# Weights cast by VectorE, a third bank pair and DMA transposes in an encoder layer

## The edit

The key and value weights are loaded as 12 f32 pieces by SyncE's queue, between the first rows of x and before the constants, into buffers that are free then, and cast to bf16 by VectorE. In the first feed-forward tile the up steps take three bank pairs in turn, later ones two. Row blocks 0 to 4 of the feed-forward are loaded, and the first ones squared and normalised, earlier in the last tile of the second stage; blocks 3 and 4 go to buffers of their own. From row block 9 on, the transposition is a DMA from the normalised row into the columns, which VectorE then scales in place, two steps later in the period than before.

```diff
+GAP = 304
+HW = 544
+H0 = 16
+GD = 9
-            HB0 = sb2("HB_0", [128, 8, 514], BF16)
+            HB0 = sb2("HB_0", [128, 8, HW], BF16)
+            stg = [r[:] for r in xr] + [r[:] for r in gsv] + [
+                wbuf[1 + k][:].rearrange("p k n -> p (k n)").bitcast(F32)[:, h * 1024:(h + 1) * 1024] for k in range(4) for h in range(2)]
...
             def xbuf(kind, n):
+                if kind == 'f' and n in (3, 4):
+                    return gsv[n - 3]
...
             def hb_bank(P):
+                if P < 4:
+                    return banks[6 + P % 2]
                 return banks[4 + 2 * ((P + 1) % 2)]
+            def up_pair(K):
+                return pairs[K % 3 if K < STEPS else K % 2]
+            def up_free(K):
+                if K < STEPS:
+                    return K - 3
+                return K - 2
...  sync_prog
                 load_x(0)
-                e.dma_start(out=gcol[:], in_=gcols[:, :]).then_inc(d_gcol, 16)
+                for n in range(4):
+                    load_wk(n)
+                e.dma_start(out=gcol[:], in_=gcols[:, :]).then_inc(d_const, 16)
+                load_x(1)
+                for n in range(4):
+                    load_wv(n)
...
-                load_x(1)
+                load_x(2)
+                for n in range(4, 8):
+                    load_wv(n)
                 load_cs(0)
-                for q in range(2, NX):
+                for q in range(3, NX):
                     load_x(q)
...
+                def columns(g):
+                    t, c = divmod(g, 4)
+                    e.wait_ge(f_xn, g + 1)
+                    if c > 0:
+                        e.wait_ge(f_halo, 2 * t)
+                        e.wait_ge(f_up, STEPS * (t - 1))
+                    else:
+                        e.wait_ge(f_cp, t - 1)
+                        e.wait_ge(f_halo, 2 * t - 2)
+                    e.dma_start_transpose(out=hb_dst(g), in_=qxn[:]).then_inc(d_ht, 16)
...  preload (the end of the second stage)
-                    for g in range(3):
-                        load_x1('f', g)
...
-                    for g in range(3, FRONT0):
-                        load_x1('f', g)
-                    for g in (1, 7, 2, 8, 3, 9):
+                    for g in (1, 8, 3, 9):
                         load_up(g)
                     load_x1('f', FRONT0)
+                    e.wait_ge(f_xn, FRONT0)
+                    for g in (7, 2):
+                        load_up(g)
...  ahead of the last tile's load of SO1
+                        if j == NST - 1:
+                            e.wait_ge(p_o, 8 * NST)
+                            e.wait_ge(v_z, 4 * NST)
+                            for g in range(3):
+                                load_x1('f', g)
+                            for g in (3, 4):
+                                e.wait_ge(d_x1st[g % 4], 16 * (g // 4 + 1))
+                                e.dma_start(out=gsv[g - 3][:], in_=x1_scr[g * 128:(g + 1) * 128, :]).then_inc(d_xg, 16)
...  feed-forward, sync_prog
+                    if front_of(P) is not None and front_of(P) >= GD:
+                        columns(front_of(P))
...  tensor_prog, up
-                    if K >= 2:
-                        e.wait_ge(f_cv, 2 * (K - 2) + 2)
+                    if up_free(K) >= 0:
+                        e.wait_ge(f_cv, 2 * up_free(K) + 2)
...
-                            ins = e.matmul(pairs[K % 2][:, t * 512:t * 512 + 258], lhsT=...,
-                                           rhs=HB[j % 2][:, kb, t * 256:t * 256 + 258], ...)
+                            ins = e.matmul(up_pair(K)[:, t * 512:t * 512 + 258], lhsT=...,
+                                           rhs=HB[j % 2][:, kb, H0 - 1 + t * 256:H0 + 257 + t * 256], ...)
...
-                        if s == 5 + late(P) and front_of(P) is not None:
+                        if s == 5 + late(P) and front_of(P) is not None and front_of(P) < GD:
...  scalar_prog, last tile of the second stage
+                        if j == NST - 1 and t == 21:
+                            square2(0)
+                            square2(1)
+                        if j == NST - 1 and t == 23:
+                            normed2(0)
+                            square2(2)
...  vector_prog
+                def hb_scale(g):
+                    e.tensor_tensor(out=hb_dst(g), in0=hb_dst(g), in1=gcol[:, 8:16].unsqueeze(2).to_broadcast([128, 8, 128]),
+                                    op=ALU.mult)._wait_ge(d_ht, 16 * (g - GD + 1)).then_inc(f_hb, 1)
...
+                e.wait_ge(d_st[0], 16 * 4)
+                for n in range(4):
+                    cast(n)
...
                 ht(0)
                 ht(1)
+                e.wait_ge(d_st[1], 16 * 8)
+                for n in range(4, 12):
+                    cast(n)
...
-                        if s == 6 + late(P) and front_of(P) is not None:
-                            hb_write(front_of(P), hb_bank(P))
-                        if s == 6 and c == 3 and j + 1 < NT:
+                        g = front_of(P)
+                        if g is not None and g < GD and s == 6 + late(P):
+                            hb_write(g, hb_bank(P))
+                        if g is not None and g >= GD and s == 8:
+                            hb_scale(g)
+                        if s == (6 if j == 0 else 9) and c == 3 and j + 1 < NT:
                             halos(j + 1)
...  gpsimd_prog
-                e.dma_start(out=wk_, in_=w_in[:, 512:1024].rearrange("(kb p) c -> p kb c", p=128)).then_inc(d_kv[0], 16)
-                for n in range(2):
-                    e.dma_start(out=wv_[:, 4 * n:4 * n + 4, :], in_=w_in[n * 512:(n + 1) * 512, 1024:2048].rearrange(
-                        "(kb p) c -> p kb c", p=128)).then_inc(d_kv[1 + n], 16)
...
                         if b < NW:
+                            if b == 0:
+                                e.wait_ge(v_wc, 12)
                             to_wbuf(b)
...
-                        if j == NST - 1 and b < FRONT0:
-                            front(b)
+                        if j == NST - 1 and b + 2 < FRONT0:
+                            front(b + 2)
```

More of the change, by code:

```diff
@@ L28 @@
        'AR0': 5120, 'AR1': 5632, 'AS0': 6144, 'AS1': 6656}
-GAP = 16
+GAP = 304
+HW = 544
+H0 = 16
+GD = 9
 UPG = [0, 2, 3, 4, 5, 0, 1, 2, 3, 4, 5]
@@ L117, in build_nc @@
         d_const = sem("d_const")
-        d_gcol = sem("d_gcol")
         d_dc = sem("d_dc")
@@ L194, in build_nc @@
             wu_a = {g: sb2("WUP%d" % g, [128, 8, 512], BF16) for g in (0, 5, 6, 1, 7, 2, 8, 3, 9)}
-            jk2 = sb2("jk2", [128, 512], BF16)
             sb2("gap", [128, GAP], BF16)
             actT = sb2("actT", [128, NQ, 128], BF16)
-            HB1 = sb2("HB_1", [128, 8, 514], BF16)
+            HB1 = sb2("HB_1", [128, 8, HW], BF16)
             acc = ring2("acc", 4, [128, 2, 256])
@@ L203, in build_nc @@
             WDN = sb2("WDN", [128, NJ, D], BF16)
+            jk2 = sb2("jk2", [128, 512], BF16)
             HB = [HB0, HB1]
@@ L232, in build_nc @@
             s_aset, s_vset, s_pset, s_z, s_g = sem("s_aset"), sem("s_vset"), sem("s_pset"), sem("s_z"), sem("s_g")
+            v_wc = sem("v_wc")
             p_ht, p_k, p_v, p_kv = sem("p_ht"), sem("p_k"), sem("p_v"), sem("p_kv")
@@ L247, in build_nc @@
             g_y, g_m, g_wrs, v_xs = sem("g_y"), sem("g_m"), sem("g_wrs"), sem("v_xs")
-            d_x, d_cs, d_kv, d_wc, d_w = sems("d_x", NX), sems("d_cs", 2), sems("d_kv", 3), sems("d_wc", NW), sems("d_w", NW)
+            d_x, d_cs, d_st, d_wc, d_w = sems("d_x", NX), sems("d_cs", 2), sems("d_st", 2), sems("d_wc", NW), sems("d_w", NW)
             d_wst = sem("d_wst")
@@ L252, in build_nc @@
             d_h, d_k, d_v, d_rp, d_rbc, d_xr = sem("d_h"), sem("d_k"), sem("d_v"), sem("d_rp"), sems("d_rbc", 2), sems("d_xr", 4)
+            d_ht = sem("d_ht")
             d_c2, d_xb, d_ost = sem("d_c2"), sems("d_xb", 3), sems("d_ost", 3)
-            d_gp = sem("d_gp")
-            d_up, d_dn = sems("d_up", 6), sems("d_dn", 2)
+            d_gp, d_xg = sem("d_gp"), sem("d_xg")
+            d_up, d_dn = sems("d_up", 6), sem("d_dn")
             f_ht, f_up, f_dn = sem("f_ht"), sem("f_up"), sem("f_dn")
@@ L280, in build_nc @@
             use = {}
-            for g in range(FRONT0):
+            for g in range(3):
                 use['f', g] = len(use)
@@ L293, in xbuf @@
             def xbuf(kind, n):
+                if kind == 'f' and n in (3, 4):
+                    return gsv[n - 3]
                 return xb[use[kind, n] % 3]
             def xready(kind, n):
+                if kind == 'f' and n in (3, 4):
+                    return d_xg, 32
                 return d_xb[use[kind, n] % 3], 16 * (use[kind, n] // 3 + 1)
@@ L317, in hb_dst @@
                     return stash[:, :, :]
-                return HB[t % 2][:, :, 1 + c * 128:129 + c * 128]
+                return HB[t % 2][:, :, H0 + c * 128:H0 + (c + 1) * 128]
             plan = {}
@@ L447, in store_rb, with load_wk, load_wv @@
```

(84 more changed lines are left out.)

## The computation

```python
h = rmsnorm(x, g_pre_mix)
q, k, v, g, u, sv, a_ret, a_sgu = split(h @ w_in)        # 512,512,1024,1024,1024,1024,1024,1024
y_ret = (layernorm(retention_fwd(q,k,v) + retention_bwd(q,k,v)) * silu(g)) @ w_ret_o   # chunks of 128, 4 heads
y_sgu = (gelu(u) * spatial_gate(layernorm(gelu(sv)))) @ w_sgu_o
x1 = x + rmsnorm((sigmoid(a_ret) * y_ret + sigmoid(a_sgu) * y_sgu) @ w_out, g_post_mix)
h2 = rmsnorm(x1, g_pre_ffn)
hid = conv3(h2 @ w_up)                                   # 2 x 2816 channels, 3 taps along the sequence
a, b = split(hid)
out = x1 + rmsnorm((gelu(a) * b) @ w_down, g_post_ffn)
```

## Where the time went without the edit

| | |
|---|---|
| time, median of 3 runs | 2357.34 us (2354.21 to 2369.8) |
| profiled execution, its own time | 2353.83 us |
| its span, slowest core (0) | 2352.3 us |
| spans of the 8 cores | 2324.3 to 2352.3 us |
| mean granted TensorE clock of core 0 | 0.981 |
| busy: TensorE, VectorE, ScalarE, GpSimd | 94%, 57%, 41%, 40% |

### Its profile

How to read it: one execution, slowest core, us unless ns; L and a number is a source line. 1 busy time by engine, 2 the same in 40 slices (tenths; PEclk the granted TensorE clock), 3 DMA queues, 4 the chain that set the end, 5 groups by cost and what they waited for, 6 DMA issues and landing times.

```text
span 2352.3 us, 41070 instructions; the slowest of 8 cores (2324.3 to 2352.3 us)
## 1 busy us (share of the span) xinstructions
PE 2210.5 (94%) x14069; PEld 1322.1 (56%) x14069; DVE 1348.4 (57%) x2219; ACT 963.4 (41%) x1673; POOL 950.0 (40%) x1641
## 2 busy tenths in 40 slices
PE   3987987999999999999999788999999999999998
PEld 1443543454544445454545356777777777777774
DVE  1754672555747464655647366666666666666662
ACT  3655532241423233242423345455455555554442
POOL 2443451433424343433424233344444444444443
PEclk8998998999999999999999899999999999999999
DMA  9999999789796769587454770011111111111112
GB/s 186 236 247 249 194 185 188 263 210 275 201 266 210 212 232 235 213 217 263 171 213 177 238 291 19 19 55 54 55 55 55 55 55 55 55 55 46 39 44 82
DMA packets 109847, 362.86 MB, mean 154 GB/s; under 512 B 9552, under 2 KB 43472, under 8 KB 87888
## 3 DMA queue, kind: packets, MB, share of 16 engines
q1 hardware_dynamic: 75408, 321.93, 41.4%
q0 software_dynamic: 34240, 38.31, 12.6%
HBM read 333.23 MB, written 95.16 MB: 182 GB/s over the span
## 4 chain that ended last, share of the span: by engine, by line
PE 79%; DMA 10%; DVE 3%; another core or an unknown queue 2%; issue 2%; POOL 2%; ACT 1%; SPq 1%; DVEq 0%; POOLq 0%; ACTq 0%
PE pb L651 25%; PE pb L693 24%; PE pb L644 13%; PE pb L711 13%; DMA sg<-x 2%; DMA xb<-x_scr 2%; DMA T<-w_in 2%; DMA uT<-x 2%; DMA wblk<-w_in 1%; DVE acc L1291 1%; PE pb L658 1%; PE pb L665 1%; DMA wbuf<-wblk 1%; DVE R L1095 1%
## 5 line engine op out<-in xcount | busy, mean ns | idle before, releaser
L1291 DVE SCALAR_TENSOR_TENSOR acc<-pb,cw,acc 128x512 f32<-128x512 f32 x704 | 526.2, 749 | 336.3 <-ACT acc L1042 297.8
L693 PE MATMUL pb<-HB,WUP 128*128 128x258 bf16 x5632 | 676.0, 273 | 26.0 <-DVE acc L1291 25.2
L693 PEld LDWEIGHTS pb<-HB,WUP 128*128 128x128 bf16 x5632 | 544.9, 97 | 173.5 <-issue 38.2
L651 PE MATMUL pb<-hT,wbuf 128*128 128x512 bf16 x2304 | 528.4, 379 | 0.0
L1485 POOL TENSOR_TENSOR actT<-acc 128x128 bf16<-128x128 f32 x704 | 298.9, 456 | 508.5 <-DVE acc L1291 492.0
L1042 ACT ACTIVATE acc<-pb,cb,cw 128x512 f32<-128x512 f32 x352 | 273.3, 776 | 438.8 <-PE pb L693 438.8
L711 PE MATMUL pb<-WDN,actT 128*128 128x512 bf16 x1408 | 354.3, 379 | 0.0
L651 PEld LDWEIGHTS pb<-hT,wbuf 128*128 128x128 bf16 x2304 | 219.0, 98 | 232.3 <-issue 0.2
L711 PEld LDWEIGHTS pb<-WDN,actT 128*128 128x128 bf16 x1408 | 136.5, 98 | 100.4
L1452 POOL TENSOR_TENSOR sg<-tmp 128x512 bf16<-128x512 f32 x64 | 80.9, 1264 | 246.2 <-DVE tmp L1259 246.2
L1095 DVE SCALAR_TENSOR_TENSOR R<-R,dc,pb 128x256 f32<-128x256 f32 x240 | 100.5, 475 | 95.3 <-PE pb L665 95.1
(11 more groups left out here) (144 smaller groups left out, 2496.2 us busy)
## 6 DMA issues: line engine op xcount, KB each, us to landing
wbuf<-wblk SPq DMA_DIRECT2D x131, 1024.0 KB, 7.5
xb<-x_scr SPq DMA_DIRECT2D x64, 512.0 KB, 4.1
out<-xb SPq DMA_DIRECT2D x32, 512.0 KB, 2.6
sg<-x SPq DMA_DIRECT2D x22, 512.0 KB, 12.9
wup_b<-w_up POOLq DMA_DIRECT2D x11, 1024.0 KB, 23.6
WUP<-wup_b SPq DMA_DIRECT2D x11, 1024.0 KB, 19.6
xr<-x SPq DMA_DIRECT2D x16, 512.0 KB, 9.5
yr<-x SPq DMA_DIRECT2D x16, 512.0 KB, 10.9
```

Of the source, the lines that this page charges most:

```text
L651: ins = e.matmul(bank(*key), lhsT=w[:, kb, (b % 4) * 128:(b % 4) * 128 + 128], rhs=rhs[:, kb, :], start=(kb == 0), stop=(kb == 7))
L693: ins = e.matmul(pairs[K % 2][:, t * 512:t * 512 + 258], lhsT=WUP[ch // 4][:, kb, (ch % 4) * 128:(ch % 4) * 128 + 128], rhs=HB[j % 2][:, k ...
L1291: stt(out=a[:], in0=u[:, :, tap:tap + 256], scalar=cw[:, ch, tap:tap + 1], in1=a[:], op0=ALU.mult, op1=ALU.add).then_inc(f_cv, 1)
```

## A guess before measuring

The prediction took TensorE to bound the kernel over most of its span. Its terms, 6 + 13 + 15 + 10 = 44 us saved, gave 2313 us, with a range of 2292 to 2342 us.

## On the chip

The kernel now needs 1.2% less time.

The changed kernel takes 2328.18 us (median of 6 runs) against 2356.45 us of the kernel before on the same chip; the ratio is 0.9883, with a 95% interval of 0.9845 to 0.9921, so 28 us less (19 to 37). One of the six executions took 2581.82 us, its four cores of one die at a granted TensorE clock of 0.86 to 0.87 where the others had 0.98 to 0.99, and the ratio leaves such slow executions out.

The account below looks back on a forecast made before the run.

Parts of the forecast that it names:

- Start: Before the V matmuls: weights could arrive about 12 us earlier, nearly full DMA engines take part back; 6 us gained.
- Entry to the feed-forward: Into the feed-forward: TensorE's 11.87 us wait for a normalised row ends, its load asked for earlier; 13 us gained.
- First tile: First feed-forward tile: third bank pair covers 0.45 us a step, only some 30 later steps gain; 15 us.
- Later rows: Later feed-forward rows: 23 rows lose eight transposes taking TensorE 0.44 us; 10 us gained.
- The strongest way to the other side: Later rows: DMA transpose takes some 18 us, VectorE stands about 8 us in 23 periods; 2460 us; slower by over 1% 0.12.

## Afterwards

### Why the prediction was right, and where a step failed

Forecast were 2313 us, 44 us less; measured were 2328 us, 28 us less. The main cause of the outcome: about 29 us gained at three groups of waits of TensorE (7.7 + 8.2 + 12.6 us by the medians of the cores, start, entry to the feed-forward and first tile), and 4.3 us lost in the seven later tiles, where a gain of 10 us was forecast. The loss is the new layout's. With the layout alone put into the kernel before, tiles 1 to 7 went from 820.4 to 830.3 us, and with the columns shifted by one more element they were back at 820.4 us. Most of what is missing against the forecast, 14 us, is of these later tiles.

- *Start, forecast 6 us: weights 12 us earlier, half of it given back to full DMA engines.* Right in kind; the size is not settled. The first V matmul came 9.9 us earlier, not 12 (medians of 45.2 and 35.3 us). In the seven executions profiled, the first stage ended at 271.0, 273.7 and 277.7 us with the old start, and at 263.2, 270.0, 269.8 and 272.3 us with the new: 5.3 us earlier on the mean, but the two sets overlap, so that mean is uncertain. From the first V matmul on, the stage took 224 to 229 us with the old start and 228 to 237 us with the new. Where the slack may have gone is seen in the stretch from 45 to 100 us (busy us and counts by engine, granted clock, DMA share, GB/s; the share is the time of all packets over that of 16 engines, and passes 1 where packets overlap), before and after:

```profile
45.00:100.00 55.00, 49.83 (x266) 24.61 (x267) 30.67 (x71) 31.76 (x52) 22.73 (x36) 0.92 0.87 207
```

```profile
45.00:100.00 55.00, 50.10 (x291) 25.91 (x290) 35.73 (x86) 35.81 (x61) 26.46 (x41) 0.97 1.07 241
```

  The DMA share was 0.87 there and is 1.07 now; behind it both kernels' chains of waits run through the loads of x. The four longest in the changed kernel (start us, us):

```profile
105.95 15.90 DMA uT<-x
126.88 24.90 DMA sg<-x
161.01 23.08 DMA uT<-x
189.50 20.93 DMA sg<-x
```

  They make 84.8 us; the same four in the kernel before made 86.1 us. That full DMA engines take the gain back fits all this, but no run isolates it.

- *Entry to the feed-forward, forecast 13 us.* Right in kind, sized by the slowest core. On the slowest core TensorE waited 11.87 us for normalised row 2. Its own load was in; ScalarE, which squares row 3 ahead of normalising row 2, stood 15.65 us for the load of row 3 behind weight loads. With that load asked for earlier the wait ended. On the eight cores of the kernel before TensorE's wait was 5.7 to 11.9 us, and the second stage became 8.2 us shorter on the median core and 12.8 us on the slowest. No run put the old order of these loads back alone.

- *First tile, forecast 15 us: a third bank pair covers 0.45 us a step, but the load of row 6 holds ScalarE near step 12.* Right, in both halves. On the median core the tile went from 111.4 to 98.8 us. With two pairs again in the changed kernel it took 113.3 us, so the third pair is worth 14.5 us. ScalarE stood 13.0 us for that load and TensorE 12.0 us behind it; with the load put ahead of the down weights the tile took 88.2 us. On the slowest core the wait came after step 16 and took back all that the first 16 steps had gained; the 28 steps behind it gained 10 us. That wait is 6.5 to 12.0 us on the eight cores, and the tile 95.7 to 101.5 us with it.

- *Later rows, forecast 10 us: 23 rows lose 0.44 us of transposes on TensorE.* This step failed, twice: it counted the transposes by their duration, and it put the cost of the new layout at nothing. First, the rows are worth 5.9 us: with all transposes back on TensorE in the changed kernel, tiles 1 to 7 took 830.6 us against 824.7. One row enters in each period of 11 up steps. In 11 of the 23 periods the transposes had filled a pause that stays (3.18 us from up step to up step with and without them), and 12 x 0.45 us is 5.4 us. Second, a term was missing: the columns now begin at element 16, so the up matmuls, which read one column earlier, begin at an odd element. The 16 matmuls of an up step take 1.80 us instead of 1.76, and 308 steps x 0.04 us are some 12 us. Measured were 9.9 us, part of it being covered by that same pause: with the new layout alone the step with the pause took 3.18 us instead of 3.29. 5.9 - 9.9 is the 4 us lost.

- *The strongest way to the other side, a transpose by DMA of 18 us that VectorE waits for.* It did not come: a transpose lands 3.7 us after its issue (6.1 at most), VectorE's scaling starts 8.0 us or more after it, and VectorE stood idle before none of the 23 scalings.

Why the columns begin at element 16 of 2 bytes: the Trainium skill, page "DMA: Bandwidth & Descriptors", section "DMA Transpose (X-bar)", asks for an SBUF address of the transpose aligned to 32 bytes. No run here shows what another address would do.

### What to carry to other kernels

When a buffer is laid out anew to suit one engine, look at where every other reader now starts: here one element of offset cost the busiest engine 9.9 us, more than the 5.9 us that the removed transposes gave. Work taken off an engine pays only at places where it does not wait anyway, so count a removed instruction by the step-to-step time, not by its duration. And a faster loop meets the next in-order load sooner: with more buffers, look at which loads stand ahead of the next one that it needs.

### What the hardware showed beyond what was expected

- A matmul of 258 bf16 columns takes 112.5 ns in the row of 16 when it reads from an odd element, and 110 ns from an even one (1.80 and 1.76 us by 16), at the same granted clock of 1.00. Even starts that are multiples of 16 elements and even starts that are not took the same 1.76 us.
- In the stretch from 1480 to 2250 us the 22 transposes by DMA, 5.77 MB in packets of 256 bytes, took 30.1 us of the 16 DMA engines, and the plain transfers, 38.27 MB in packets of 4096 bytes, 109.5 us: 5.2 against 2.9 us a MB. The Trainium skill, page "Advanced Engine Details and Errata", section "X-Bar Transpose (TRN2)", says that "TRN2 transpose DMAs are as fast as regular DMAs". The packets here disagree for this shape, and the measurement decides; VectorE's scalings waited for none of them, and the DMA engines were idle for four fifths of that time.
- VectorE's scaling in place takes 1216 ns for 128x1024 bf16, the same as its write from PSUM did in the kernel before (1216 ns).
